# Remaining decays of x taken from the running sums, and the decayed keys turned by VectorE and placed by ScalarE

## The chip, the cores and the metric

One core of one Trainium2 chip. The metric is the device time in microseconds of one execution of the whole program; a kernel's time is the median of its runs.

## What is computed

Two transformer blocks in float32 on 256 tokens of width 2048. The change lies in the second block, in the gated linear attention (GLA) of the 256 tokens of x: two chunks of 128 tokens, four heads, two directions. Cut to what matters (the backward direction runs the same scan on flipped tensors):

```python
def gla_scan(q, k, v, log_a, s0):
    def step(s, inp):
        qc, kc, vc, gc = inp
        b = jnp.cumsum(gc, axis=2)
        b_last = b[:, :, -1:, :]
        rel = jnp.where(tri, b[:, :, :, None, :] - b[:, :, None, :, :], -jnp.inf)
        scores = jnp.einsum('bhid,bhjd,bhijd->bhij', qc, kc, jnp.exp(rel))
        o = jnp.einsum('bhij,bhje->bhie', scores, vc) + jnp.einsum('bhid,bhde->bhie', qc * jnp.exp(b), s)
        s = jnp.exp(b_last[:, :, 0, :, None]) * s + jnp.einsum('bhjd,bhje->bhde', kc * jnp.exp(b_last - b), vc)
```

`exp(b_last - b)` is the remaining decay: what each token's key still loses up to the end of its chunk. The last line needs it for x once per direction (chunk 0 forward, chunk 1 backward).

## The kernel before

**Stages.** The program is one long row of weight matmuls. Every stage reads its weights in chunks of 512 KB through a ring of four slots; a group of chunks makes 512 output columns for all 256 tokens by seven quarter products (Q1, Q2, Q6, Q7, Q5, Q3, Q4 in this order, `chunk`, L636) instead of eight. VectorE makes the sums of weight blocks that three of these need (`step_first` and `step_last`, L1098 to L1109), two chunks ahead of TensorE, and folds the finished products into the output (`gather_blocks`, L1131 to L1141). ScalarE copies product Q1 out first (`first_keep`, L2008).

**Order of the work.** Each engine runs its own list strictly in order; there is no scheduler. In the stage called mix (x times `w_in_2`, ten groups of four chunks) the table `MIX_BESIDE` says which small items each engine does beside or behind chunk (g, c). On TensorE the items of (g, c) stand behind that chunk's matmuls. On VectorE and ScalarE they stand in that chunk's place of the list; for an item `level`, VectorE's `level_open` stands ahead of the weight sums, `level_close` between their two halves, and ScalarE's two exponentials ahead of every other item of the place.

**The GLA of x in this stage.** `cum` (behind chunk (1, 3)): TensorE forms the running sums of the log decays with features on partitions, in PSUM banks 4 to 7 (L942), and ScalarE keeps them in `b_t` (L2377). `q_turn` and `q_place` ((2, 0)): VectorE transposes q in 32x32 blocks (L1190) and ScalarE puts the blocks where they belong in 16 copies (L2045), after which features stand on partitions. `rem` ((2, 1)): TensorE multiplies a triangle of ones by the log decays `la` with tokens on partitions (L949, banks 6 and 7), one product per direction, and ScalarE takes the exponential into `qe` (L2395). `kdec` ((2, 2)): VectorE multiplies `qe` by `k_tok`, the keys with tokens on partitions (L1687). `upd` ((4, 0) and (4, 2)): TensorE multiplies these decayed keys by the values (L960).

**Levels.** The scores inside a chunk of tokens are built in eight levels (`level`, n, l). For each, VectorE subtracts a reference from `b_t` into `e_buf` (L1608, `level_open`), ScalarE takes two exponentials of `e_buf` (L2345; the first half is for keys, the second for queries), GpSimd multiplies the keys (L2720) and VectorE the queries (L1623, `level_close`), and TensorE multiplies the two (L977). Level (0, 0) stands at (2, 2), level (0, 1) at (2, 3).

**Waits that matter.** TensorE begins a level's matmuls when `lv_k` and `lv_q` say that both factors are there. A new group writes the accumulators of the group before, so its first chunk waits in `product_free`:

```python
freed = {Q2: 1, Q7: 3, Q3: 4}
if j in freed:
    pe.wait_ge(s["acc_free"], 4 * before + freed[j])
```

that is, Q2 waits for the first of the gather's four adds, Q7 for the third, Q3 for the fourth; Q1 waits for ScalarE's copy. GpSimd's two loads of modulation weights (`mod_loads(2)`, L2595) overwrite the triangle `tri`, and so wait for its last reader.

Of the kernel before, what the change touches and what calls it, by code (L numbers as in the profile page):

```python
# [10 lines left out]
ALU = mybir.AluOpType  # L11
# [4 lines left out]
P = 128  # L16
# [127 lines left out]
def build(nc, a, out):  # L144
    with ExitStack() as ctx:
# [71 lines left out]
        def act_pair(at):  # L217
# [86 lines left out]
            "forms_ffn2", "forms_h", "forms_h2", "forms_hx", "forms_m", "forms_mix", "forms_w2", "den_ready", "x_first", "w_first", "sums_first", "gates_squashed",  # L304
            "g_opened", "gate_loaded", "gate_ready", "gate_stored", "hidden_done", "job_acc", "half_done", "kdec_ready", "kt_kept", "la_done", "la_exp", "la_ready",
            "levels_loaded", "lv_diff", "lv_done", "lv_exp_k", "lv_exp_q", "lv_k", "lv_q", "lv_taken", "masks_loaded", "max_ready",
# [16 lines left out]
        def ktiles(w):  # L323
# [35 lines left out]
                      (1, 0): [("la", 1), ("k_turn",)], (1, 1): [("k_place",), ("la_end", 1)],  # L359
                      (1, 3): [("gather", 1), ("cum",)], (2, 0): [("q_turn",), ("q_place",)], (2, 1): [("rem", 0), ("rem", 1)],  # L360
                      (2, 2): [("level", 0, 0), ("kdec", 0), ("kdec", 1)],
                      (2, 3): [("level", 0, 1), ("gather", 2)], 
# [27 lines left out]
        def level_of(items):  # L390
# [3 lines left out]
        TURN0 = {"heads": 0, "probs": 7, "merged": 15, "ffn": 19, "up": 23, "ctx": 45, "mix2": 49, "ws": 53, "k": 54, "q": 55,  # L394
                 "y0": 56, "u0": 57, "y1": 58, "u1": 59, "ffn2": 58, "up2": 62}
        PLACE0 = {"heads": 0, "probs": 7, "merged": 15, "ffn": 19, "ctx": 23, "mix2": 27, "ffn2": 29}
# [177 lines left out]
        def _(pe):  # L574
# [338 lines left out]
            for g, c, items in beside(MIX_BESIDE, 10):  # L913
# [3 lines left out]
                for item in items:  # L917
# [19 lines left out]
                    elif item[0] == "cum":  # L937
# [7 lines left out]
                        mm.then_inc(s["cum_done"], 1)  # L945
                    elif item[0] == "rem":
                        r = item[1]
                        pe.wait_ge(s["cum_kept"], 1)
                        mm = pe.matmul(PS[:, 6 + r, :], tri[:, 2 + r, :], la[:, r, r, :], start=True, stop=True)  # L949
                        mm.then_inc(s["rem_done"], 1)  # L950
                    elif item[0] == "upd":
                        r = item[1]
                        pe.wait_ge(s["kdec_ready"], 3 + r)
                        kept_all(pe, G0["mix"] + VV_GROUP + 1)
                        if r == 0:
                            pe.wait_ge(s["rem_exp"], 3)
                        else:
                            pe.wait_ge(s["state_ready"], 3)
                        for hd in range(GH):
                            mm = pe.matmul(PS[:, 6 + hd // 2, (hd % 2) * T:(hd % 2) * T + T],  # L960
                                           qe[:, r, hd * P:(hd + 1) * P], vv[:, r, hd * T:(hd + 1) * T],
                                           start=True, stop=True)
# [109 lines left out]
        def _(ve):  # L1072
# [539 lines left out]
            def level_close(n, l):  # L1612
                take(lv)
                if lv >= 2:
                    ve.wait_ge(s["lv_done"], lv - 1)
                if lv == 0:
                    ve.wait_ge(s["rem_done"], 3)
                    ve.wait_ge(s["q_kept"], 1)
                if l < 7:
                    size = LEVELS[l]  # L1620
                    ve.wait_ge(s["lv_exp_q"], lv + 1 - n)
                    for half in range(2):
                        op = ve.tensor_tensor(block_half(ql[:, lv % 2, :], size, half),  # L1623
                                              token_half(q_t, n, size, half),
                                              block_half(e_buf[:, 1 - half, :], size, half), ALU.mult)
                    op.then_inc(s["lv_q"], 1)
                else:
                    ve.tensor_scalar(ql[:, lv % 2, :].rearrange("p (h i) -> p h i", i=P),
                                     q_t[:, :, n * P:(n + 1) * P], 2.0, None, ALU.mult).then_inc(s["lv_q"], 1)
# [22 lines left out]
            for g, c, items in beside(MIX_BESIDE, 10):  # L1652
# [8 lines left out]
                for item in items:  # L1661
# [22 lines left out]
                    elif item[0] == "kdec":  # L1684
                        r = item[1]
                        ve.wait_ge(s["rem_exp"], 2 + r)
                        ve.tensor_tensor(qe[:, r, :], qe[:, r, :], k_tok[:, r, :], ALU.mult)\  # L1687
                            .then_inc(s["kdec_ready"], 1)
                        if r == 1:
                            ve.memset(s_t[:], 0.0)  # L1690
                    elif item[0] == "wsum_take":
# [307 lines left out]
        def _(act):  # L1999
# [338 lines left out]
            for g, c, items in beside(MIX_BESIDE, 10):  # L2338
# [21 lines left out]
                for item in items:  # L2360
# [31 lines left out]
                    elif item[0] == "rem":  # L2392
                        r = item[1]
                        act.wait_ge(s["rem_done"], 2 + r)
                        act.activation(qe[:, r, :], PS[:, 6 + r, :], ACT.Exp).then_inc(s["rem_exp"], 1)  # L2395
                    elif item[0] == "ws_place":
# [108 lines left out]
        def _(pool):  # L2505
# [177 lines left out]
            for row in range(0, P, 32):  # L2683
# [19 lines left out]
                .then_inc(s["ws_spread"], 16)  # L2703
            pool.wait_ge(s["rem_done"], 3)
            mod_loads(2)
# [94 lines left out]
```

## Time and profile before

| | |
|---|---|
| median of 3 runs | 2707.28 us (2707.27 to 2708.39) |
| the profiled execution | 2707.41 us, of which the span is 2705.6 us |
| TensorE matmul (PE) | 2693.7 us busy, 100% of the span |
| TensorE weight load (PEld) | 1725.2 us, 64% |
| VectorE (DVE) | 2108.5 us, 78% |
| ScalarE (ACT) | 861.7 us, 32% |
| GpSimd (POOL) | 315.0 us, 12% |
| mean granted TensorE clock | 0.999 |

The span runs from the first to the last recorded work; 1.8 us of the execution lie around it. A busy share says how long an engine had an instruction in hand, over the whole program; what one place is worth is read from the order of start times there. All times below are counted from the start of the span.

### The profile page before, as it was taken

To read this page: it belongs to the slowest core of one execution; us is meant where nothing else is said; L and a number is where in the kernel's file an instruction comes from. 1 tells how busy PE (TensorE), PEld (TensorE's weight loads), DVE (VectorE), ACT (ScalarE), POOL (GpSimd) and SP (SyncE) were. 2 spreads that over 40 slices of the span, in tenths; PEclk is the share of its full clock that TensorE was granted. 3 is DMA by queue.
4 is the path that set the end of the run, shared out by engine and by line. 5 is a ranking of instruction groups with operands and counts; after the bars stand their busy time and mean duration, and the time that the engine had idled before them with its cause. 6 is when DMAs were issued, how large, how long until landed. Compare 5 with 4: busy or idle time off the path is not lost.

```text
span 2705.6 us, 27692 instructions
## 1 busy us (share of the span) xinstructions
PE 2693.7 (100%) x9684; PEld 1725.2 (64%) x9684; DVE 2108.5 (78%) x3066; ACT 861.7 (32%) x1986; POOL 315.0 (12%) x500
## 2 busy tenths in 40 slices
PE   9999999999999999999999999999999999999998
PEld 8888888886444444444447888888444444444487
DVE  7988887987999999998887677886866667664444
ACT  2455655332453534530036442331321211111000
POOL 2112231000101111010101012100010010100000
PEclk9999999999999999999999999999999999999999
DMA  8888777677666667668775655554576676656554
GB/s 279 246 264 255 250 236 232 206 235 237 218 221 219 214 218 221 221 233 275 259 273 167 172 171 141 148 186 157 172 223 219 214 221 217 187 164 202 174 175 132
DMA packets 277660, 571.88 MB, mean 211 GB/s; under 512 B 26056, under 2 KB 27420, under 8 KB 277008
## 3 DMA queue, kind: packets, MB, share of 16 engines
q1 hardware_dynamic: 244384, 460.05, 54.3%
q0 software_dynamic: 32704, 109.73, 12.5%
q8 instruction: 76, 1.25, 0.2%
q14 instruction: 64, 0.52, 0.1%
q10 hardware_dynamic: 432, 0.34, 0.0%
HBM read 565.91 MB, written 4.11 MB: 211 GB/s over the span
## 4 chain that ended last, share of the span: by engine, by line
PE 77%; issue 20%; DVE 1%; POOL 1%; POOLq 1%; DMA 0%; DVEq 0%; ACT 0%; ACTq 0%
PE PS L651 44%; PE PS L636 30%; PE PS L665 0%; DMA ring<-in_w_branch_a 0%; PE PS L924 0%; PE PS L774 0%; PE PS L800 0%; PE PS L977 0%; PE PS L722 0%; POOLq L2583 0%; POOL mem L2584 0%; PE PS L779 0%; POOLq L2581 0%; POOL small L2711 0%; PE PS L696 0%
## 5 line engine op out<-in xcount | busy, mean ns | idle before, releaser
L1098 DVE TENSOR_TENSOR sums<-ring 128x512 f32<-128x512 f32 x429 | 299.8, 699 | 411.6 <-PE PS L651 260.3
L651 PE MATMUL PS<-sums,mem 128*128 128x512 f32 x1100 | 561.5, 592 | 0.0
L636 PE MATMUL PS<-ring,mem 128*128 128x256 f32 x1936 | 543.8, 380 | 0.1
L636 PE MATMUL PS<-sums,mem 128*128 128x256 f32 x1792 | 533.0, 379 | 0.0
L651 PE MATMUL PS<-ring,act_t 128*128 128x512 f32 x1056 | 511.0, 592 | 1.4 <-issue 1.0
L651 PE MATMUL PS<-ring,mem 128*128 128x512 f32 x880 | 438.6, 592 | 0.0
L636 PEld LDWEIGHTS PS<-ring,mem 128*128 128x128 f32 x1936 | 365.9, 190 | 52.1 <-issue 2.1
L651 PEld LDWEIGHTS PS<-sums,mem 128*128 128x128 f32 x1100 | 209.0, 190 | 263.1 <-issue 262.8
L636 PEld LDWEIGHTS PS<-sums,mem 128*128 128x128 f32 x1792 | 340.5, 190 | 46.3
L651 PEld LDWEIGHTS PS<-ring,act_t 128*128 128x128 f32 x1056 | 200.1, 190 | 251.2 <-issue 246.6
L2008 ACT COPY first_q<-PS 128x256 f32<-128x256 f32 (+1 forms) x73 | 32.5, 445 | 1010.5 <-PE PS L651 669.0
L2043 ACT COPY mem<-mem 32x256 f32<-32x256 f32 (+1 forms) x784 | 313.4, 400 | 123.2 <-DVE mem L1935 84.8
L1109 DVE TENSOR_TENSOR sums<-sums,ring 128x512 f32<-128x512 f32 x429 | 302.1, 704 | 14.9
L1231 DVE SCALAR_TENSOR_TENSOR mem<-mem,small 128x1024 f32<-128x1024 f32 x240 | 302.0, 1279 | 8.6 <-DMA mem<-in_w_mod 8.5
L1107 DVE TENSOR_TENSOR sums<-sums,ring 128x512 f32<-128x512 f32 x429 | 302.0, 704 | 0.0
L1099 DVE TENSOR_TENSOR ring<-ring 128x512 f32<-128x512 f32 x431 | 300.8, 698 | 0.0
L651 PEld LDWEIGHTS PS<-ring,mem 128*128 128x128 f32 x880 | 167.0, 190 | 209.6 <-issue 208.3
L2595 POOL DMA_DIRECT2D mem<-in_w_mod x192 | 103.8, 541 | 1438.9 <-DVE mem L1231 1241.3
L636 PE MATMUL PS<-ring,act_t 128*128 128x256 f32 x976 | 265.1, 379 | 0.0
L636 PEld LDWEIGHTS PS<-ring,act_t 128*128 128x128 f32 x976 | 184.7, 190 | 26.8 <-issue 1.4
L651 PE MATMUL PS<-sums,act_t 128*128 128x512 f32 x352 | 179.8, 592 | 0.1
L651 PEld LDWEIGHTS PS<-sums,act_t 128*128 128x128 f32 x352 | 66.8, 190 | 84.6 <-issue 84.6
(305 smaller groups left out, 1935.3 us busy)
## 6 DMA issues: line engine op xcount, KB each, us to landing
ring<-in_w_in SPq DMA_DIRECT2D x240, 512.0 KB, 4.1
mem<-in_w_mod POOLq DMA_DIRECT2D x192, 512.0 KB, 4.7
ring<-in_w_up SPq DMA_DIRECT2D x176, 512.0 KB, 4.4
ring<-in_w_ffn_in SPq DMA_DIRECT2D x176, 512.0 KB, 4.6
ring<-in_w_down SPq DMA_DIRECT2D x88, 512.0 KB, 4.9
ring<-in_w_ffn_out SPq DMA_DIRECT2D x88, 512.0 KB, 3.8
ring<-in_w_out SPq DMA_DIRECT2D x64, 512.0 KB, 3.8
ring<-in_w_branch_a SPq DMA_DIRECT2D x16, 512.0 KB, 4.3
```

Source lines behind the costliest of these rows:

```text
L636: mm = pe.matmul(product(g, j), of(j, 2 * (c if part is None else part) + q), weights(j, n, q), start=lead and opens, stop=tail, skip_grou ...
L651: mm = pe.matmul(product(g, j), of(j, c), weight[j], start=lead, stop=tail, skip_group_check=True)
L1098: ve.tensor_tensor(one, b11, b12, ADD).then_inc(s["sums_ready"], 1)
L1099: ve.tensor_tensor(b12, b22, b12, ADD)
L1107: ve.tensor_tensor(two, one, b22, ADD).then_inc(s["sums_ready"], 1)
L1109: ve.tensor_tensor(three, two, b21, ADD).then_inc(s["sums_ready"], 1)
L1231: op = ve.scalar_tensor_tensor(acc[which], wm[:, h % 2, :], col, acc[which], MUL, ADD)
L2008: act.copy(to, product(g, Q1)).then_inc(s["first_kept"], 1)
L2043: act.copy(to, from_[:, :, 0:tiles, b_, :])
L2595: pool.dma_start(wm[:, h % 2], w_mod[:, kt, col:col + 2 * CN]).then_inc(wm_loaded[h % 2], 16)
```

## The change

TensorE no longer makes the remaining sums. Since the running sums and their total are already in `b_t` (the total is the column of the last token, or of the first for the backward direction), ScalarE takes `exp(total - running sum)` from there, head by head, with the total as the bias. This leaves the remaining decays with features on partitions, so VectorE multiplies them by `k_t`, the keys in that layout. `upd` needs tokens on partitions, so VectorE then transposes the decayed keys in 32x32 blocks and ScalarE places the blocks, in 16 copies, into `k_tok`. `upd` reads `k_tok`. The three other waits for `rem_done` now wait for `cum_done`. The counters of block turns behind this one move on by one.

```diff
-                      (1, 3): [("gather", 1), ("cum",)], (2, 0): [("q_turn",), ("q_place",)], (2, 1): [("rem", 0), ("rem", 1)],
-                      (2, 2): [("level", 0, 0), ("kdec", 0), ("kdec", 1)],
+                      (1, 3): [("gather", 1), ("cum",)], (2, 0): [("q_turn",), ("q_place",)], (2, 1): [("rem",)],
+                      (2, 2): [("level", 0, 0), ("kdec",), ("kdec_place",)],
...
-                    elif item[0] == "rem":
-                        r = item[1]
-                        pe.wait_ge(s["cum_kept"], 1)
-                        mm = pe.matmul(PS[:, 6 + r, :], tri[:, 2 + r, :], la[:, r, r, :], start=True, stop=True)
-                        mm.then_inc(s["rem_done"], 1)
                     elif item[0] == "upd":
                         r = item[1]
-                        pe.wait_ge(s["kdec_ready"], 3 + r)
+                        pe.wait_ge(s["kdec_placed"], 1)
...
-                            pe.wait_ge(s["rem_exp"], 3)
+                            pe.wait_ge(s["cum_kept"], 1)
...
-                                           qe[:, r, hd * P:(hd + 1) * P], vv[:, r, hd * T:(hd + 1) * T],
+                                           k_tok[:, r, hd * P:(hd + 1) * P], vv[:, r, hd * T:(hd + 1) * T],
...
                 if lv == 0:
-                    ve.wait_ge(s["rem_done"], 3)
+                    ve.wait_ge(s["cum_done"], 1)
...
                     elif item[0] == "kdec":
-                        r = item[1]
-                        ve.wait_ge(s["rem_exp"], 2 + r)
-                        ve.tensor_tensor(qe[:, r, :], qe[:, r, :], k_tok[:, r, :], ALU.mult)\
-                            .then_inc(s["kdec_ready"], 1)
-                        if r == 1:
-                            ve.memset(s_t[:], 0.0)
+                        ve.wait_ge(s["rem_exp"], 2)
+                        for r in range(2):
+                            part = qe[:, r, :].rearrange("p (h i) -> p h i", i=P)
+                            ve.tensor_tensor(part, part, k_t[:, :, r * P:(r + 1) * P], ALU.mult)
+                        flat = qe.rearrange("p r f -> p (r f)")
+                        turn_in_blocks(flat, flat)
+                        ve.memset(s_t[:], 0.0)
...
                     elif item[0] == "rem":
-                        r = item[1]
-                        act.wait_ge(s["rem_done"], 2 + r)
-                        act.activation(qe[:, r, :], PS[:, 6 + r, :], ACT.Exp).then_inc(s["rem_exp"], 1)
+                        act.wait_ge(s["cum_kept"], 1)
+                        for r in range(2):
+                            edge = HD - 1 if r == 0 else 0
+                            for hd in range(GH):
+                                whole = b_t[:, r, r, hd * P + edge:hd * P + edge + 1]
+                                op = act.activation(qe[:, r, hd * P:(hd + 1) * P], b_t[:, r, r, hd * P:(hd + 1) * P],
+                                                    ACT.Exp, bias=whole, scale=-1.0)
+                        op.then_inc(s["rem_exp"], 1)
+                    elif item[0] == "kdec_place":
+                        turned(act, "kdec", 0)
+                        for a_ in range(4):
+                            for b_ in range(4):
+                                from_ = qe[32 * a_:32 * a_ + 32].rearrange("p r (h b c) -> p r h b c", b=4, c=32)
+                                to = k_tok[32 * b_:32 * b_ + 32].rearrange("p r (h d) -> p r h d", d=P)
+                                act.copy(to[:, :, :, 32 * a_:32 * a_ + 32], from_[:, :, :, b_, :])
+                        act.drain().then_inc(s["kdec_placed"], 1)
...
-            pool.wait_ge(s["rem_done"], 3)
+            pool.wait_ge(s["cum_done"], 1)
             mod_loads(2)
```

Where this moves instructions, first ScalarE at (2, 0) to (2, 3), from the placing of q to the copy of Q1 of group 2, before:

```order
L2045 ACTIVATE mem<-mem 32x2x4x32 [waits blocks_turned]
L2045 ACTIVATE mem<-mem 32x2x4x32 x15
L2395 ACT_TABLE_LOAD
L2395 ACTIVATE mem<-PS 128x512 [waits rem_done] x2
L2345 ACTIVATE mem<-mem 128x2x4x64 [waits lv_diff]
L2345 ACTIVATE mem<-mem 128x2x4x64
L2345 ACTIVATE mem<-mem 128x2x8x32 [waits lv_diff]
L2345 ACTIVATE mem<-mem 128x2x8x32
L2008 COPY first_q<-PS 128x256 [waits acc_free,acc_done]
```

and with the change, whose line numbers differ a little (L2342 is the exponential of a level, L2404 the copies of `kdec_place`):

```order
L2042 ACTIVATE mem<-mem 32x2x4x32 [waits blocks_turned]
L2042 ACTIVATE mem<-mem 32x2x4x32 x15
L2395 ACT_TABLE_LOAD
L2395 ACTIVATE mem<-mem 128x128 [waits cum_kept]
L2395 ACTIVATE mem<-mem 128x128 x7
L2342 ACTIVATE mem<-mem 128x2x4x64 [waits lv_diff]
L2342 ACTIVATE mem<-mem 128x2x4x64
L2404 COPY mem<-mem 32x8x32 [waits blocks_turned]
L2404 COPY mem<-mem 32x8x32 x15
L2342 ACTIVATE mem<-mem 128x2x8x32 [waits lv_diff]
L2342 ACTIVATE mem<-mem 128x2x8x32
L2005 COPY first_q<-PS 128x256 [waits acc_free,acc_done]
```

The 16 copies now stand between the exponentials of level (0, 0) and those of level (0, 1).

Second, VectorE from `level_close` of level (0, 0) to `level_close` of level (0, 1), before:

```order
L1623 TENSOR_TENSOR mem<-mem 128x4x64 [waits lv_exp_q,q_kept,rem_done]
L1623 TENSOR_TENSOR mem<-mem 128x4x64
L1107 TENSOR_TENSOR sums<-sums,ring 128x512 [waits sums_ready]
L1109 TENSOR_TENSOR sums<-sums,ring 128x512 [waits sums_ready]
L1687 TENSOR_TENSOR mem<-mem 128x512 [waits rem_exp] x2
L1690 MEMSET mem 128x512
L1608 TENSOR_TENSOR mem<-mem 128x512 [waits lv_k]
```

and with the change:

```order
L1619 TENSOR_TENSOR mem<-mem 128x4x64 [waits lv_exp_q,q_kept,cum_done]
L1619 TENSOR_TENSOR mem<-mem 128x4x64
L1103 TENSOR_TENSOR sums<-sums,ring 128x512 [waits sums_ready]
L1105 TENSOR_TENSOR sums<-sums,ring 128x512 [waits sums_ready]
L1684 TENSOR_TENSOR mem<-mem 128x512 [waits rem_exp]
L1684 TENSOR_TENSOR mem<-mem 128x512
L1186 STREAM_TRANSPOSE mem<-mem 128x1024
L1687 MEMSET mem 128x512
L1604 TENSOR_TENSOR mem<-mem 128x512 [waits lv_k]
```

The transposition is new, behind the two products and ahead of `level_open` of level (0, 1).

## Rows read from the trace of the kernel before

**Rows 1.** The page: the span, and TensorE's busy time in it.
```profile
span 2705.6 us, 27692 instructions
...
PE 2693.7 (100%) x9684; PEld 1725.2 (64%) x9684; DVE 2108.5 (78%) x3066; ACT 861.7 (32%) x1986; POOL 315.0 (12%) x500
```

**Rows 2.** Windows: stretch, its length, busy us per engine, granted clock, DMA share, GB/s.
```profile
1576.00:1582.00 6.00, 6.00 (x33) 5.39 (x33) 2.38 (x3) 4.87 (x9) 0.00 (x0) 1.00 0.20 50
```

**Rows 3.** Timeline of PE: start, us, engine, line, operation, count: the removed products.
```profile
1588.91 1.88 PE L949 MATMUL PS<-mem 128*128 128x512 f32 x4
1590.63 1.03 PE L636 MATMUL PS<-ring,mem 128*128 128x256 f32 x4
```

**Rows 4.** Timeline of ACT, chunks (2, 0) to (2, 3); in brackets idle and releaser.
```profile
1578.92 6.79 ACT L2045 ACTIVATE mem<-mem 32x256 f32<-32x256 f32 x16
1585.84 1.28 ACT L2395 ACT_TABLE_LOAD   x1
1590.83 0.60 ACT L2395 ACTIVATE mem<-PS 128x512 f32<-128x512 f32 x1 [0.26 <-PE PS L949]
1591.45 1.15 ACT L2345 ACTIVATE mem<-mem 128x512 f32<-128x512 f32 x2
1598.57 1.15 ACT L2345 ACTIVATE mem<-mem 128x512 f32<-128x512 f32 x2 [5.97 <-DVE mem L1608]
```

**Rows 5.** Groups by line and shape on ACT: count, busy us, mean ns, idle before.
```profile
L2144 ACT ACTIVATE mem<-mem,small 128x256 f32<-128x256 f32 x32 | 15.9, 498 | 31.5 <-DVE small L1359 31.5
...
L2423 ACT ACTIVATE mem<-mem 128x512 f32<-128x512 f32 x20 | 12.6, 631 | 36.6 <-DVE mem L1141 35.0 <-DVE mem L1849 0.3
...
L2423 ACT ACTIVATE mem<-mem 128x256 f32<-128x256 f32 x8 | 3.3, 417 | 12.6 <-DVE mem L1837 5.7 <-DVE mem L1820 3.5 <-DVE mem L1827 1.8
```

**Rows 6.** Timeline of ACT: 16 placing copies in another place of the program.
```profile
1474.85 6.60 ACT L2043 COPY mem<-mem 32x256 f32<-32x256 f32 x16
```

**Rows 7.** Timeline of DVE, chunks (2, 0) to (2, 3) and the gather of group 2.
```profile
1577.27 1.25 DVE L1190 STREAM_TRANSPOSE mem<-mem 128x1024 f32<-128x1024 f32 x1
...
1589.79 0.69 DVE L1099 TENSOR_TENSOR ring<-ring 128x512 f32<-128x512 f32 x1
1592.73 1.36 DVE L1623 TENSOR_TENSOR mem<-mem 128x256 f32<-128x256 f32 x2 [2.26 <-ACT mem L2345]
...
1595.34 1.28 DVE L1687 TENSOR_TENSOR mem<-mem 128x512 f32<-128x512 f32 x2
...
1599.75 1.72 DVE L1623 TENSOR_TENSOR mem<-mem 128x256 f32<-128x256 f32 x2
...
1602.96 0.69 DVE L1131 TENSOR_TENSOR mem<-PS,first_q 128x512 f32<-128x512 f32 x1 [0.16 <-PE PS L636]
...
1604.26 0.69 DVE L1137 TENSOR_TENSOR mem<-PS,mem 128x512 f32<-128x512 f32 x1
```

**Rows 8.** Timeline of PE: level (0, 1), then Q1 and Q2, and Q7, of chunk (3, 0).
```profile
1603.62 0.46 PE L977 MATMUL PS<-mem 128*32 128x32 f32 x32
1604.01 1.13 PE L636 MATMUL PS<-ring,mem 128*128 128x256 f32 x4
...
1605.41 0.59 PE L636 MATMUL PS<-ring,mem 128*128 128x256 f32 x2
```

**Rows 9.** Timeline of POOL: the two loads that wait for the triangle's last reader.
```profile
1591.09 1.06 POOL L2595 DMA_DIRECT2D mem<-in_w_mod  x2 [45.41 <-PE PS L949]
```

**Rows 10.** Windows of the program's end, columns as in rows 2: the granted clock.
```profile
2697.00:2698.00 1.00, 0.81 (x4) 0.38 (x2) 0.16 (x2) 0.03 (x1) 0.19 (x1) 1.00 0.80 324
...
2700.00:2701.00 1.00, 0.00 (x0) 0.00 (x0) 1.00 (x1) 0.00 (x0) 0.00 (x0) 0.64 0.00 0
```

**Rows 11.** Timeline of PE: matmuls of ones, at the start and at a late place.
```profile
1.42 3.36 PE L722 MATMUL PS<-ones 128*128 128x128 f32 x14 [1.42 <-POOLq L2602]
...
7.13 1.05 PE L665 MATMUL PS<-ring,act_t 128*128 128x256 f32 x4
...
1896.08 3.58 PE L722 MATMUL PS<-ones 128*128 128x128 f32 x30
```

More of the change, by code:

```diff
@@ L304, in build @@
             "forms_ffn2", "forms_h", "forms_h2", "forms_hx", "forms_m", "forms_mix", "forms_w2", "den_ready", "x_first", "w_first", "sums_first", "gates_squashed",
-            "g_opened", "gate_loaded", "gate_ready", "gate_stored", "hidden_done", "job_acc", "half_done", "kdec_ready", "kt_kept", "la_done", "la_exp", "la_ready",
+            "g_opened", "gate_loaded", "gate_ready", "gate_stored", "hidden_done", "job_acc", "half_done", "kdec_placed", "kdec_ready", "kt_kept", "la_done", "la_exp", "la_ready",
             "levels_loaded", "lv_diff", "lv_done", "lv_exp_k", "lv_exp_q", "lv_k", "lv_q", "lv_taken", "masks_loaded", "max_ready",
@@ L394, in build @@
         TURN0 = {"heads": 0, "probs": 7, "merged": 15, "ffn": 19, "up": 23, "ctx": 45, "mix2": 49, "ws": 53, "k": 54, "q": 55,
-                 "y0": 56, "u0": 57, "y1": 58, "u1": 59, "ffn2": 58, "up2": 62}
+                 "kdec": 56, "y0": 57, "u0": 58, "y1": 59, "u1": 60, "ffn2": 59,
+                 "up2": 63}
         PLACE0 = {"heads": 0, "probs": 7, "merged": 15, "ffn": 19, "ctx": 23, "mix2": 27, "ffn2": 29}
```

## The prediction

> **What bounds the kernel now.** I read the page first: TensorE is busy 2693.7 of 2705.6 us [rows 1], so the kernel is one row of matmuls, and only two things change its time: matmuls that leave that row, and gaps that open in it. Hence the second view, the timelines of four engines around the change, chunks (2, 0) to (3, 0) of the stage mix. In all of these TensorE stands still nowhere; its neighbours have room, for instance 6.00 us busy in a stretch where VectorE works 2.38 us and the DMA queues 0.20 of the time [rows 2]. The question is whether the neighbours, with the work they are given, still deliver before TensorE asks.
>
> **What is removed.** The two products are four instructions, started at 1588.91; the next chunk starts at 1590.63 [rows 3]. TensorE's row gets shorter by 1.72 us. It has been waiting for nothing here, so that all of it counts: from here on TensorE asks for everything 1.72 us earlier.
>
> **ScalarE's new exponentials.** ScalarE is done with the table load at 1585.84 + 1.28 = 1587.12 and then waited for the products; its two exponentials ended at 1590.83 + 0.60 = 1591.43 [rows 4]. Now it can go on at 1587.12, since the running sums are there since before q was placed. The trace has no 128x128 exponential with a bias column from SBUF. The nearest is one of 128x256 with such a bias, 498 ns; 256 columns less cost 631 - 417 = 214 ns, so 128 less cost 107, and one takes about 0.39 us [rows 5]. Two large exponentials in a row take 1.15 us [rows 4] where one such takes 0.63, so the start of the second hides 0.11; eight take between 7 x 0.28 + 0.39 = 2.4 and 8 x 0.39 = 3.1 us, and no more than 8 x 0.50 = 4.0 if they cost what the 256 wide one does. I take 2.5, nearest to the pair that does overlap: they end at 1589.6, 1.8 us earlier than before. The exponentials of level (0, 0) follow (1.15 us) to 1590.8, and VectorE can open `level_close` 0.13 us later, at 1590.9, where it did at 1592.73 [rows 7]. Its own half of weight sums ends at 1590.48 [rows 7], so it couldn't have started much earlier.
>
> **VectorE.** From the start of `level_close` to that of `kdec` it took 1595.34 - 1592.73 = 2.61 us, and the two products 1.28 [rows 7]; they now read one strided operand, which I price at nothing, as the level products read strided ones too. So the products end at 1590.9 + 3.9 = 1594.8. A drain and the transposition (1.25 us by the one for q [rows 7]) bring it to 1596.15. VectorE has been ahead by then, and the clearing of `s_t` and the opening of level (0, 1) come about when they did. What VectorE gets more is thus covered; uncovered, it would be 1.3 us.
>
> **ScalarE's placing, and the wait that it makes.** Sixteen copies took 6.60 us elsewhere [rows 6]. With 0.05 to 0.1 us for the wake-up they run from 1596.2 to 1602.8. Behind them in ScalarE's list stand the exponentials of level (0, 1), which ran at 1598.57 [rows 4]. They now start at 1602.9, 4.3 us later. Two things hang on them. From their start to the end of the query product that TensorE needs it was 1599.75 + 1.72 - 1598.57 = 2.90 us [rows 4, 7]: now 1605.8. TensorE was ready for this level at 1603.62 [rows 8] and now is at 1601.90. **It waits 3.95 us**, until 1605.85.
>
> Next, the gather of group 2 stands on VectorE behind `level_close`. Before, VectorE came to it 1602.80 - 1601.47 = 1.33 us after that and had 0.16 us to wait for TensorE [rows 7]; with its drain I count 1.4: start 1607.2, first add done 1607.9, third add 1604.26 + 0.69 - 1602.96 = 1.99 us after the start, at 1609.2. TensorE gets through the level (1604.01 - 1603.62 = 0.39 [rows 8]) and Q1 (two instructions of 256 columns, like one of the removed 512 wide ones: 1.72 / 4 = 0.43) by 1606.7, waits 1.2 us for the first add before Q2, does Q2 and Q6 and waits again for the third: Q7 starts at 1609.25, where it did at 1605.41 [rows 8]. **Together 3.84 us later than before**, the saved 1.72 already taken off (3.95 + 1.2 + 0.4 of waits). After that every engine is late by the same amount, and the levels that follow have as much room as they had.
>
> **Edits that I price at nothing.** GpSimd's two loads of modulation weights went out at 1591.09, on the removed products [rows 9], and can now go right after the running sums, near 1577. The weight ring shares the DMA engines, yet in that stretch they are used 0.20 of the time [rows 2]; 1 MB there delays a chunk by a few us at most, and the sums are made two chunks, 12 us, ahead. Nobody reads these loads in this stage. `upd` reads another buffer of the same shape, five chunks later, when the placing is long done.
>
> **The clock.** Before, TensorE never stood still this long between matmuls: of 11.9 us without one [rows 1], 1.42 lie ahead of the first [rows 11] and 7.79 behind the last [rows 10], so 2.7 in all between. At the end of the program one sees what follows: its last matmul ends at 2697.81, and the granted clock, 1.00 in that stretch, is 0.64 on the mean from 2700 to 2701 [rows 10], so it went from the upper level (1.00, 2.4 GHz) to the lower (0.5, 1.2 GHz) near 2700.3, when the engine had stood for some 2.5 us. A wait of 3.95 us is longer. What a low clock costs is seen at the start: 14 matmuls of ones take 3.36 us, where 30 of the same take 3.58 later; by 7.13 the weight matmuls have their normal pace [rows 11]. Much of it is hidden here: at half speed the level and Q1 take 1.64 us instead of 0.82 and still end before the first add (1607.5 against 1607.9). After that half speed costs 0.4 us for Q2 and Q6, and 0.5 us for each further us. 
>
> **The sum.** 2707.41 (the profiled execution: its span and the 1.8 us around it) + 3.84 + 0.7 = **2711.9 us**, 0.17% above the median of 2707.28 (the profiled execution is 0.13 us above that). Bounds: the chain can begin 0.4 us earlier (VectorE free at 1590.48), the copies take 0.2 less and the clock nothing: 2710.4 or, with a wake-up hidden, 2710; exponentials at 4.0 us and the clock at 1.5 give 2707.4 + 3.84 + 1.5 + 1.5 = 2714.2.
>
> **Rivals.**
> - *A slow restart (slower than can be mistaken).* Place: TensorE at level (0, 1) and chunk (3, 0). Mechanism: the wait drops the clock and the waits of the gather that follow keep it from rising. Point: 0.2%, about what a measurement of this kernel can tell from no change, is 5.4 us, so 1.6 us above the 3.84; that needs half speed until about 1612, 6 us after the restart. For: the start of the program, where it was low from 1.42 to near 7 [rows 11]. Against: it is the upper end there too, and half of the time is hidden. Time 2713 to 2714.5. Dearer exponentials lead to the same place. Chance 0.23.
> - *No wait: the placing is hidden.* Place: ScalarE at (2, 2). Then 1.72 us are gained, 2705.7 us. It needs the exponentials of level (0, 1) by 1599.0, so all 16 copies before that, so a start at 1592.4, when VectorE hasn't begun the products. For: ScalarE stood idle 5.97 us there [rows 4]; against: the idle time lies ahead of what has to be placed. Chance 0.05.
> - *The early loads collide.* The change does what it says, yet the 1 MB of modulation weights delays the ring's chunk that VectorE sums for (2, 3), and TensorE waits at a chunk too: 1 to 3 us more, 2713 to 2715. Against: the idle queues [rows 2]. Chance 0.04.
>
> **How the numbers follow.** The forecast has 0.68. Its own range, 2710 to 2713, I widen by a part of the slow restart to **2709.6 to 2714.2**; left out are the hidden placing, the worst of the rest and my own slips on the low side. Faster by over 0.2% (below 2701.9) would take more than the whole removed work: 0.01. Slower by over 0.2% (above 2712.7): the slow restart, nearly all of it, and part of the collision: 0.24. Within: 0.75.
>
> **What would show it.** Right: TensorE's four instructions are gone; L2395 has eight instructions of 0.39 us ending near 1589.6; ScalarE copies from 1596.2 to 1602.8 with the exponentials of level (0, 1) right behind; a gap of 4 us on TensorE ahead of the second level, put down to VectorE's query product, and a second of about 1 us behind Q1 of chunk (3, 0); a granted clock below 1.00 shortly after. Wrong: no gap there (the forecast falls, 2705.7), a gap at another place, or exponentials that take over 0.5 us each.

## The result and the profile after

The kernel with the change takes 2712.82 us (median of 14 runs, 2712.27 to 2714.19), the one before 2707.72 (14 runs beside them, 2706.71 to 2708.39). The ratio is 1.0019, with a 95% interval of 1.0012 to 1.0026: 5.1 us slower, just inside the 0.2% within which the prediction speaks of no change; the interval reaches past it. The forecast was 2711.9, its range 2709.6 to 2714.2.

The profiled execution of after is the slowest of its 14 (2714.19 us, 1.4 above the median). It stands 6.8 us above the profiled one of before; the two spans, 2712.4 and 2705.6, say the same. Of the page, the first lines, which answer to [rows 1]:

```profile
span 2712.4 us, 27709 instructions
...
PE 2695.0 (99%) x9680; PEld 1725.7 (64%) x9680; DVE 2109.2 (78%) x3067; ACT 869.1 (32%) x2008; POOL 314.8 (12%) x500
```

TensorE's four instructions are gone (9684 to 9680), ScalarE has 22 more. TensorE is busy 1.3 us longer although it has less to do: a first sign that some of its work ran at a lower clock. ScalarE's timeline over chunks (2, 1) to (2, 3), which answers to [rows 4]:

```profile
1585.59 1.28 ACT L2395 ACT_TABLE_LOAD   x1
1586.89 2.45 ACT L2395 ACTIVATE mem<-mem 128x128 f32<-128x128 f32 x8
1589.24 1.13 ACT L2342 ACTIVATE mem<-mem 128x512 f32<-128x512 f32 x2
1595.84 6.61 ACT L2404 COPY mem<-mem 32x256 f32<-32x256 f32 x16 [5.47 <-DVE mem L1186]
1602.55 1.15 ACT L2342 ACTIVATE mem<-mem 128x512 f32<-128x512 f32 x2
```

The copies wait for VectorE's transposition (L1186), and the exponentials of level (0, 1), which started at 1598.57, start at 1602.55, right behind the copies. What this does to VectorE ([rows 7]):

```profile
1594.56 1.25 DVE L1186 STREAM_TRANSPOSE mem<-mem 128x1024 f32<-128x1024 f32 x1
...
1603.73 1.39 DVE L1619 TENSOR_TENSOR mem<-mem 128x256 f32<-128x256 f32 x2 [4.80 <-ACT mem L2342]
...
1606.96 0.69 DVE L1127 TENSOR_TENSOR mem<-PS,first_q 128x512 f32<-128x512 f32 x1 [0.51 <-issue]
...
1608.26 0.69 DVE L1133 TENSOR_TENSOR mem<-PS,mem 128x512 f32<-128x512 f32 x1
```

and to TensorE ([rows 8]):

```profile
1601.13 0.59 PE L637 MATMUL PS<-sums,mem 128*128 128x256 f32 x2
1605.18 0.46 PE L973 MATMUL PS<-mem 128*32 128x32 f32 x32 [3.45 <-DVE mem L1619]
1605.57 0.70 PE L637 MATMUL PS<-ring,mem 128*128 128x256 f32 x2
1607.71 1.22 PE L637 MATMUL PS<-ring,mem 128*128 128x256 f32 x2 [1.45 <-DVE mem L1127]
1608.72 1.06 PE L637 MATMUL PS<-sums,mem 128*128 128x256 f32 x2
```

It waits 3.45 us ahead of level (0, 1), for VectorE's query product, and 1.45 us ahead of Q2, for the first add of the gather. The level (0.46 us) and Q1 (0.70) between the two waits have their normal length; from Q2 on, a pair of matmuls takes 1.06 us where it takes 0.59. The windows of this stretch (columns as in [rows 2]) give the clock:

```profile
1605.00:1606.00 1.00, 0.82 (x34) 0.65 (x34) 0.97 (x3) 0.00 (x0) 0.00 (x0) 1.00 0.00 0
1606.00:1607.00 1.00, 0.26 (x2) 0.00 (x0) 0.49 (x2) 0.00 (x0) 0.00 (x0) 0.81 0.00 0
1607.00:1608.00 1.00, 0.29 (x1) 0.29 (x2) 0.91 (x2) 0.00 (x0) 0.00 (x0) 0.50 0.03 8
...
1612.00:1613.00 1.00, 1.00 (x4) 0.73 (x4) 0.91 (x3) 0.00 (x0) 0.00 (x0) 0.50 0.00 0
1613.00:1614.00 1.00, 1.00 (x5) 0.86 (x4) 0.65 (x2) 0.32 (x1) 0.00 (x0) 0.78 0.00 0
```

The granted clock is still at the upper level (1.00, 2.4 GHz) when TensorE resumes, and at the lower (0.50, 1.2 GHz) from 1607 to 1613, most of which TensorE works through without a gap. The mean granted clock of the whole execution is 0.998 in all 14 runs of after, and 0.999 or 1.000 in every run of the other kernels for which it is listed, before among them: the fall is not peculiar to the profiled run.

The rows also show a third, smaller loss, at level (0, 6), 50 us later:

```profile
1657.39 0.46 PE L973 MATMUL PS<-mem 128*32 128x32 f32 x32 [0.66 <-DVE mem L1619]
```

Before that VectorE waits for a chunk of weights. Here SP's queue had put out an 8 KB store (L529, `store_gate`) that took 13.1 us to land, with weight chunks behind it:

```profile
1645.53 0.69 DVE L1094 TENSOR_TENSOR sums<-ring 128x512 f32<-128x512 f32 x1 [4.68 <-DMA ring<-in_w_in]
```

The kernel before has the same store. VectorE waits 2.37 us there for the same chunk, and 2.05 us for the next (0.85 in after); its query product then ends at 1650.47, 0.11 us ahead of TensorE at 1650.58, so that TensorE waits for nothing.

To set profiles beside each other I count from the start of the `cum` products, the last place that the change doesn't touch; that start itself lies anywhere from 1572.5 to 1573.4 in the profiles of this study, which is scatter from earlier in the program. In us from there, the starts of three levels:

| kernel | level (0, 1) | level (0, 5) | level (0, 6) |
|---|---|---|---|
| before | 30.36 | 70.69 | 77.32 |
| after | 32.18 | 77.04 | 84.39 |
| ones_in_gap | 32.22 | 74.66 | 81.29 |
| place_later | 28.65 | 70.20 | 77.28 |
| place_halves | 28.86 | 73.02 | 80.62 |
| halves_ones | 28.87 | 71.34 | 77.97 |
| later_with_products | 30.37 | 70.70 | 78.27 |

### The profile page after: what moved, and what is told of

Same layout as the page of the kernel before. It is cut to its first block, busy times and chain, and to the rows that moved or that the text cites. A ratio compares the mean times of both kernels' runs of the same rounds, so it can differ in the third digit from the quotient of the medians.

```text
span 2712.4 us, 27709 instructions
## 1 busy us (share of the span) xinstructions
PE 2695.0 (99%) x9680; PEld 1725.7 (64%) x9680; DVE 2109.2 (78%) x3067; ACT 869.1 (32%) x2008; POOL 314.8 (12%) x500
## 3 DMA queue, kind: packets, MB, share of 16 engines
q8 instruction: 76, 1.25, 0.2%
## 4 chain that ended last, share of the span: by engine, by line
PE 76%; issue 20%; DVE 1%; ACT 1%; POOL 1%; POOLq 1%; DMA 0%; DVEq 0%; ACTq 0%
PE PS L652 44%; PE PS L637 30%; PE PS L666 0%; DMA ring<-in_w_in 0%; PE PS L801 0%; PE PS L925 0%; PE PS L775 0%; ACT mem L2042 0%; ACT mem L2404 0%; DVE mem L1619 0%; PE PS L723 0%; PE PS L806 0%; PE PS L780 0%; POOL small L2721 0%; PE PS L973 0%
```

## The experiments

The theory to be tested was the **wait chain**: 16 copies ahead of level (0, 1)'s exponentials make TensorE wait, and the lower clock that follows adds to it. Its rivals: the early loads of modulation weights take bandwidth, or VectorE's added transposition costs time by itself.

**place_later** puts the copies behind the exponentials, and nothing else:

```diff
-                      (2, 2): [("level", 0, 0), ("kdec",), ("kdec_place",)],
-                      (2, 3): [("level", 0, 1), ("gather", 2)], 
+                      (2, 2): [("level", 0, 0), ("kdec",)],
+                      (2, 3): [("level", 0, 1), ("kdec_place",), ("gather", 2)], 
```

> The 16 placing copies stand one place later in ScalarE's list, behind the exponentials of level (0, 1) and the copy of Q1; VectorE's part of the change stays. My theory (the copies block the exponentials behind them): both waits of TensorE go, the clock stays up, and only the saving of 1.72 us is left: 2707.7 - 1.7 = 2706.0 us. Rival (VectorE's transposition, ahead of the opening of level (0, 1), is what makes it late): TensorE still waits some us ahead of that level, about 2710 us. Rival (the early loads of modulation weights, or the exponentials): no change against the changed kernel, 2712.8 us.

Measured: 2707.3 us (11 runs, 2706.16 to 2707.84) beside 2707.7 (33 runs) of before; ratio 0.9998 [0.9990, 1.0007]. The 5.1 us are gone, with the early loads and all the rest of the change still in place. But the 2706.0 of the theory is missed by 1.3 us: the kernel is no faster than before. TensorE's timeline of it, level (0, 1) and the first matmuls of chunk (3, 0):

```profile
1601.38 0.46 PE L973 MATMUL PS<-mem 128*32 128x32 f32 x32
1601.77 0.70 PE L637 MATMUL PS<-ring,mem 128*128 128x256 f32 x2
1602.99 0.70 PE L637 MATMUL PS<-ring,mem 128*128 128x256 f32 x2 [0.52 <-DVE mem L1127]
...
1604.28 0.70 PE L637 MATMUL PS<-ring,mem 128*128 128x256 f32 x2 [0.17 <-DVE mem L1133]
```

Level (0, 1) now comes 1.71 us earlier than before (28.65 against 30.36), which is the whole of the removed products. But by level (0, 5) only 0.49 of it is left: the other 1.22 us is lost here, ahead of Q2 and Q7, where TensorE waits for VectorE's gather. Where nothing waits, Q2 starts 0.43 us after Q1 and Q7 0.86 after Q2 (the prediction's distance for two instructions, and twice that); here it is 1.22 and 1.29, so 0.79 + 0.43 = 1.22 us late. (The brackets give less, 0.52 and 0.17, since they count from the recorded end of the pair before; in an unbroken row a pair starts ahead of that end, 0.43 us after the start of one that lasts 0.59.) From the query product of level (0, 0) on, VectorE works without a pause of 0.1 us to the end of its sums, at 1601.73; the gather follows 0.51 us later, a break that the profile puts down to no other engine:

```profile
1601.04 0.69 DVE L1105 TENSOR_TENSOR sums<-sums,ring 128x512 f32<-128x512 f32 x1
1602.24 0.69 DVE L1127 TENSOR_TENSOR mem<-PS,first_q 128x512 f32<-128x512 f32 x1 [0.51 <-issue]
```

**place_halves** leaves eight copies ahead of the exponentials and puts eight behind:

```diff
-                      (2, 2): [("level", 0, 0), ("kdec",), ("kdec_place",)],
-                      (2, 3): [("level", 0, 1), ("gather", 2)], 
+                      (2, 2): [("level", 0, 0), ("kdec",), ("kdec_place", 0, 2)],
+                      (2, 3): [("level", 0, 1), ("kdec_place", 2, 4), ("gather", 2)], 
...
-                        for a_ in range(4):
+                        for a_ in range(lo, hi):
```

> Half of the copies (8) stay ahead of level (0, 1), the other 8 go behind. My theory: the wait ahead of the level shrinks by 8 x 0.41 = 3.3 us, from the 4.0 of the changed kernel's trace to 0.7; behind Q1 of the next chunk 1.2 to 1.4 us stay, since the gather still follows on VectorE; the clock does not fall. TensorE is later than before by 0.55 us: 2708.3 us. Rival (the number of copies does not matter, the wait comes from VectorE): still about 2710 us or more.

Measured: 2709.8 us (2707.62 to 2710.86) beside the same 2707.7; ratio 1.0006 [0.9997, 1.0015]. That is more than the 2708.3 of the theory, and near the rival's 2710; the runs spread over 3.2 us. The trace excludes the rival's wait ahead of the level, and shows something else. TensorE:

```profile
1601.38 0.46 PE L973 MATMUL PS<-mem 128*32 128x32 f32 x32
...
1603.91 0.70 PE L637 MATMUL PS<-ring,mem 128*128 128x256 f32 x2 [1.44 <-DVE mem L1127]
...
1605.20 1.00 PE L637 MATMUL PS<-ring,mem 128*128 128x256 f32 x2 [0.16 <-DVE mem L1133]
```

and the windows:

```profile
1604.00:1605.00 1.00, 1.00 (x4) 0.58 (x4) 0.91 (x2) 0.00 (x0) 0.00 (x0) 1.00 0.28 102
1605.00:1606.00 1.00, 0.84 (x4) 0.64 (x4) 0.91 (x3) 0.00 (x0) 0.00 (x0) 0.73 0.00 0
1606.00:1607.00 1.00, 1.00 (x4) 0.82 (x3) 1.00 (x2) 0.00 (x0) 0.00 (x0) 0.50 0.00 0
...
1608.00:1609.00 1.00, 1.00 (x4) 0.78 (x4) 0.91 (x2) 0.00 (x0) 0.00 (x0) 0.56 0.00 0
```

Level (0, 1) has no wait to speak of; one wait of 1.44 us is left (and one of 0.16 behind it), and the clock falls all the same, for some 3 us.

**halves_ones** asks whether that is the whole of the miss. It fills the 1.44 us of place_halves with products of ones that nothing reads:

```diff
                         mm = pe.matmul(product(g, j), of(j, 2 * (c if part is None else part) + q), weights(j, n, q),
                                        start=lead and opens, stop=tail, skip_group_check=True)
+                        if lead and j == Q1 and g == G0["mix"] + 3:
+                            turns_of_ones(5, 7)
```

> place_halves (eight of the sixteen placing copies ahead of level (0,1)'s exponentials, eight behind) with 10 extra products of the matrix of ones on TensorE behind the first gather multiplication of group 2's lead chunk, some 0.6 us of work whose results nothing uses, in the stretch in which place_halves' TensorE waited 1.44 us and the clock fell. If place_halves' miss (2709.8 where 2708.3 was expected) is the clock's, the clock stays at 1.00 through this stretch and the time comes to 2708.0 to 2708.6, with a narrower spread than place_halves had. If the miss is anything else, TensorE's wait for instance moving the weights' transfers, the time stays at 2709.8 or, with the added work, goes to 2710.4.

Measured: 2707.66 us (2707.24 to 2708.18) beside 2707.15 (15 runs); ratio 1.0001 [0.9992, 1.0010]. More work, less time, and a spread of 0.9 us instead of 3.2. The theory had 0.3 to 0.9 us above before (2708.0 to 2708.6 against 2707.7), and it is 0.5. The ten products take 1.28 us, not some 0.6.

```profile
1602.57 0.70 PE L637 MATMUL PS<-ring,mem 128*128 128x256 f32 x2
1603.10 1.28 PE L725 MATMUL PS<-ones 128*128 128x128 f32 x10
1604.71 0.70 PE L637 MATMUL PS<-ring,mem 128*128 128x256 f32 x2 [0.33 <-DVE mem L1129]
```

Q2 comes 2.53 us after level (0, 1) here (1604.71 - 1602.18) and in place_halves (1603.91 - 1601.38): the products of ones move nothing. But from level (0, 1) to (0, 5) it is 42.47 us against 44.16. The 1.69 us between are the clock's, which these windows of halves_ones show at 1.00:

```profile
1605.00:1606.00 1.00, 0.84 (x4) 0.39 (x3) 0.86 (x2) 0.00 (x0) 0.00 (x0) 1.00 0.06 21
1606.00:1607.00 1.00, 0.99 (x5) 0.89 (x6) 0.95 (x2) 0.00 (x0) 0.00 (x0) 1.00 0.00 0
```

**ones_in_gap** does the same for the change itself: its wait of 3.45 us is filled with products of ones, and the waits for VectorE stay.

```diff
                     elif item[0] == "level":
+                        if lv == 1:
+                            pe.wait_ge(s["cum_kept"], 1)
+                            turns_of_ones(16, 7)
                         pe.wait_ge(s["lv_q"], lv + 1)
```

> The changed kernel with 16 products of ones (128x128, results unused) on TensorE behind chunk (2, 3), which take about 3.8 us of its wait of 4.0. My theory (wait 3.84 us net, and the rest is the clock): the clock stays at 1.00, the two waits keep their ends, and the time is 2707.7 + 3.8 = 2711.5, with a narrower spread than the changed kernel's 2712.3 to 2714.2. Rival (the clock costs nothing that counts, all of it is the wait): 2712.8 us as with the change.

Measured: 2710.94 us (2710.83 to 2711.11) beside 2707.7; ratio 1.0012 [1.0003, 1.0021]. TensorE:

```profile
1601.54 3.73 PE L723 MATMUL PS<-ones 128*128 128x128 f32 x32
1605.20 0.46 PE L976 MATMUL PS<-mem 128*32 128x32 f32 x32
...
1607.70 0.70 PE L637 MATMUL PS<-ring,mem 128*128 128x256 f32 x2 [1.41 <-DVE mem L1130]
```

and the windows:

```profile
1604.00:1608.00 4.00, 2.59 (x47) 2.02 (x46) 3.36 (x6) 0.00 (x0) 0.83 (x1) 1.00 0.19 74
1608.00:1612.00 4.00, 3.83 (x18) 3.05 (x17) 3.78 (x7) 0.00 (x0) 0.00 (x0) 1.00 0.00 0
```

Level (0, 1) and Q2 start at the same times as in after, to 0.02 us, so the waits are the same; the granted clock is 1.00 in each stretch of 4 us from 1600 to 1616. This separates the two parts of the loss. Waits: level (0, 5) comes 74.66 - 70.69 = 3.97 us later than before. Clock: from level (0, 1) to (0, 5) it is 42.44 us here and 44.86 in after, 2.42 more. In medians, after stands 2712.82 - 2710.94 = 1.9 us above ones_in_gap; that holds the clock and also what late weights add in after (0.66 us in its profile, none here), which medians can't separate. The waits are less in medians than in profiles, too: 2710.94 - 2707.7 = 3.24 us, 0.6 below the theory's 3.8. The runs of before beside it spread over 1.8 us; what makes up the 0.7 us between 3.97 and 3.24 is not shown. And the wait of 1.41 us ahead of Q2 is as long as the one that the fall follows in place_halves (1.44), yet none follows it here.

**later_with_products** gives place_later two products of the size of the removed ones at (2, 1), into the same banks; nothing reads them.

```diff
+                    elif item[0] == "rem":
+                        pe.wait_ge(s["cum_kept"], 1)
+                        for r in range(2):
+                            pe.matmul(PS[:, 6 + r, :], ones[:], x_tok[:, r, 0:CN], start=True, stop=True)
```

> As place_later, with two 512 wide products put back on TensorE where the removed ones stood (of x and ones, results unused). My theory: everything else of the change is hidden, so this is the time of before within 0.3 us, 2707.7, and 1.7 us above place_later. Rival (the change costs hidden work elsewhere): slower than before by more than 0.5 us.

Measured: 2707.64 us (2707.4 to 2708.52) beside 2707.7; ratio 1.0001 [0.9992, 1.0010]. Levels (0, 1) and (0, 5) come when they did before, to 0.01 us (the table). With TensorE's row as long as before, everything else that the change adds is hidden up to there, the early loads included; at level (0, 6) this profile is 0.95 us late (see turned_early_gate). The kernel lies only 0.3 us above place_later, not 1.7, since place_later had not kept the saving.

**turned_early** removes the second loss, by moving VectorE's part of the work to chunk (2, 0), where [rows 7] have room between the transposition of q and the weight sums; the exponentials go ahead of the placing of q.

```diff
-                      (1, 3): [("gather", 1), ("cum",)], (2, 0): [("q_turn",), ("q_place",)], (2, 1): [("rem",)],
-                      (2, 2): [("level", 0, 0), ("kdec",), ("kdec_place",)],
-                      (2, 3): [("level", 0, 1), ("gather", 2)], 
+                      (1, 3): [("gather", 1), ("cum",)], (2, 0): [("q_turn",), ("rem",), ("q_place",), ("kdec",)],
+                      (2, 2): [("level", 0, 0)],
+                      (2, 3): [("level", 0, 1), ("kdec_place",), ("gather", 2)], 
...
                         ve.wait_ge(s["rem_exp"], 2)
+                        ve.wait_ge(s["kt_kept"], 1)
```

> The exponentials of the remaining decays stand ahead of the placing of q on ScalarE, the products and the transposition of the keys in VectorE's idle time of chunk (2, 0) to (2, 1), and the copies behind level (0, 1) as in place_later. Theory A (what place_later did not gain went to VectorE: the transposition, 1.25 us, delays the gather of group 2, behind which TensorE waited 0.5 + 0.2 us and lost 1.2): now the gather is in time and the saving of 1.7 us stays, but for what the store of the gate takes: 2706.0 to 2706.4 us. Theory B (the saving is lost behind, at the slow store of the gate in (4, 0) to (4, 2), whatever happens ahead of it): 2707.3 us as place_later.

Measured: 2705.5 us (2705.23 to 2705.88) beside 2707.12 (33 runs, 2706.7 to 2708.96); ratio 0.9994 [0.9985, 1.0003]. All 11 runs lie below all 33 of before, by 1.6 us in the medians, and 1.72 is what the removed products took. Theory A had 1.3 to 1.7 below before. In the profile of turned_early, levels (0, 1) and (0, 5) start 28.65 and 68.99 us after `cum`, both 1.7 us earlier than before. So in these runs this version is faster than both kernels, though by less than 0.2%, and the 95% interval still reaches 1. Its gather waits for TensorE again, as it did before:

```profile
1583.60 1.25 DVE L1186 STREAM_TRANSPOSE mem<-mem 128x1024 f32<-128x1024 f32 x1
...
1599.90 0.69 DVE L1127 TENSOR_TENSOR mem<-PS,first_q 128x512 f32<-128x512 f32 x1 [0.78 <-PE PS L637]
```

What moved is VectorE's two products (1.28 us) together with the transposition. That the transposition alone makes up the loss of place_later follows from its size, 1.25 us against 1.22, and not from a run.

**turned_early_placed_first** asks whether the copies may then stand ahead of level (0, 1) after all: turned_early with `("kdec_place",)` back at (2, 2).

> As turned_early, but the 16 copies stand where the change put them, ahead of the exponentials of level (0, 1). My theory (the copies cost because they can begin only when the keys are turned, at 1596): now they can begin at 1590.4 and end at 1597.0, before these exponentials are due, so no wait: 2706.0 to 2706.4 us as turned_early. Rival (copies ahead of these exponentials cost in any case): above 2709 us.

Measured: 2705.4 us (2705.24 to 2706.51) beside 2707.12; ratio 0.9994 [0.9985, 1.0003]. ScalarE's timeline:

```profile
1590.48 6.60 ACT L2405 COPY mem<-mem 32x256 f32<-32x256 f32 x16
1597.18 1.15 ACT L2343 ACTIVATE mem<-mem 128x512 f32<-128x512 f32 x2
```

The place in the list was not the harm by itself. It was the place together with a late start: the same copies, begun 5.4 us earlier than in after (1590.48 against 1595.84), let the level's exponentials start at 1597.18, and TensorE doesn't wait for level (0, 1).

**turned_early_gate and before_gate** test the late weights at level (0, 6). In turned_early and in before, the 8 KB store goes out after group 8 of the weights instead of group 4.

```diff
-                if g == 4:
+                if g == 8:
                     store_gate(0)
```

> As turned_early, with the slow store of the gate (8 KB in single elements, 13 us, in the queue of the weights) four groups later, behind the levels. Theory A: 0 to 0.4 us below turned_early, 2705.9 us, and narrower. Theory B: the whole saving shows only here, 2706.0, 1.3 below turned_early.

> The kernel before with the store of the gate four groups later. If late weights behind this store cost TensorE something in part of the runs of the kernel before: 0.2 to 0.6 us below it, 2707.2, with a narrower spread. If not: 2707.7 us.

Measured: turned_early_gate 2705.25 us (2704.88 to 2705.8), before_gate 2707.21 (2706.83 to 2707.45), both beside 2707.12 of before; ratios 0.9993 [0.9984, 1.0002] and 1.0000 [0.9991, 1.0009]. The wait at level (0, 6), 0.4 us in turned_early's profile, is in neither profile. The medians of turned_early and turned_early_gate differ by 0.25 us, with overlapping runs, which does not settle that the move is worth anything; before gains nothing (the expected 2707.2 is met in the number only, as the runs of before beside it stand at 2707.12). Whether the change brings this wait about is not shown either: with the store in its old place, six of the eight profiles with the change have it, and the one of before does not, by 0.11 us.

## Why the prediction was right, and where it wasn't

**The forecast's class and range held, by a little.** Slower, within 0.2% and inside the range; yet 0.9 us above the forecast. It is 0.1 above the 2712.7 that the prediction names as the line to slower by over 0.2%, which goes by a median of 2707.28; by the 2707.72 of the runs beside it the line lies at 2713.1. In medians the 0.9 us come apart like this: before stood 0.3 us above the 2707.41 of the sum, the waits were 3.24 us for 3.84 (ones_in_gap), and the clock, together with the late weights, 1.9 for 0.7. So two misses partly cancel, and that the time came so near is in part luck. The lower bound is also added up wrong: 2707.41 + 3.84 - 0.4 - 0.2 is 2710.65, not 2710.4.

**Right: the removed products, ScalarE's exponentials and copies.** The products were worth 1.71 us wherever nothing waits (28.65 against 30.36 in place_later), against 1.72 forecast. The eight exponentials take 2.45 us, 388 ns each, against 2.5 and 390. Adding the 0.26 us by which after is early at `cum`, they end at 1589.6, the copies run from 1596.1 to 1602.7 and the level's exponentials start at 1602.8: forecast 1589.6, 1596.2, 1602.8 and 1602.9.

**Right: the chain of waits.** Forecast 3.95, 1.2 and 0.4 us less 1.72, together 3.84; measured, with the clock kept up, 3.97 (ones_in_gap). The parts, by distances of starts as in place_later: level (0, 1) 32.22 - 28.65 = 3.57 us late, Q2 another 1.68 (1607.70 - 1605.59 - 0.43), Q7 another 0.43. The level came 0.4 us earlier than forecast, since the query product took 1.39 us and not 1.72, and the wait at Q2 is longer by as much. The first add ends at 1607.9 (with the 0.26), as forecast. What fixes the sum is VectorE's arrival at the gather, and that came out right by two misses that cancel: the product ended 0.4 us earlier, and the gather began 1.84 us behind it, where the forecast had 1.4.

**Mis-sized: the clock, 0.7 us.** I had put its cost between 0 and 1.5; in the profiled execution it is 2.42. Two steps failed. I let the fall come inside the wait, so that the slow level and Q1 would be hidden by the wait for the first add ("Much of it is hidden here"). In fact the level and Q1 ran at full speed, and the clock fell in 1606 to 1607, when nothing of the slow stretch was left to hide but Q2 and Q6. And I let it rise 3 to 6 us after the wait, which no row within the program gave; it rose in 1613 to 1614, 8 us after the level began. The price follows from these rows: half speed from Q2 at 1607.71 to a rise near 1613.4 (0.78 on the mean in that us) costs 2.9 us, of which the 0.43 that Q7 waits in ones_in_gap is hidden; 2.4 are left. The start of the program, from which I read the low clock and its length, shows only the pace: the granted clock there is listed as 1.00 in each us from 1 to 8, though 14 products of ones take nearly as long as 30 later [rows 11], so that it doesn't tell how long a low clock lasts. The Trainium skill (TensorE: Matmul & The Clock Gate, Part 1: The HAM clock gate (the "warmup" mystery)) says that the lower speed is the default and that activity lifts it; this trace agrees, as the lower speed follows the stands (0.50 from 1607 to 1613) and stays away where the longer one is filled with work (1.00 in ones_in_gap).

**The rival that was nearest.** The slow restart, at 2713 to 2714.5 with a chance of 0.23, needed half speed until about 1612 and was in fact what the profiled execution shows (2714.19, until 1613). The median lies between it and the forecast.

**Right only because the forecast's wait came: "What VectorE gets more is thus covered".** In after, VectorE stands 4.80 us ahead of the query product, so its transposition costs nothing there. Take the wait away and it is uncovered: place_later loses 1.22 us at the gather, nearly the 1.25 of the transposition and the 1.3 that I gave for it uncovered. That is why place_later only ties with before. The early loads cost nothing that shows up to level (0, 5), as I had priced them (later_with_products).

**Not foreseen: late weights at level (0, 6)**, 0.66 us in after's profile and 0 to 0.9 in the others. The profiled times add up: 2707.41 + 3.97 of waits + 2.42 of clock + 0.66 of late weights - 0.26 of the earlier start = 2714.20, measured 2714.19. What makes TensorE wait there in one execution and not in another is open: the slow store stands in the same place in before, in whose profile TensorE doesn't wait. That moving the store removes the wait was seen in two profiles, not in medians.

## What to carry to other kernels

A copy chain put into an in-order engine's list is priced by what stands behind it: move it behind the work that the bounding engine asks for next, or start it early enough to be through by then; both took the loss away here. When a wait on the bounding engine goes, look at once for the work that it covered. And price a stall of TensorE by its length plus the slow matmuls behind it, which in the profile of after cost 2.4 us on top of 4.0 (in medians 1.9, late weights included, on top of 3.2).

## What the runs showed of the hardware

- The granted clock can fall after a stall, when work has begun again. In after TensorE stood 3.45 us, worked for a us at 1.00, waited 1.45 us, and the clock was 0.81 in the second of these waits and 0.50 for the 6 us that followed, most of it spent at work. Which of the two stands brings the fall is not shown: with the first one filled it stays away.
- Shorter stands can do it as well: in place_halves a wait of 1.44 us, with work at full speed on both sides of it, was followed by 0.73, 0.50, 0.50 and 0.56. This cost 1.69 us in its profiled run; its 11 runs spread over 3.2 us, and over 0.9 with the wait filled by ten products of ones. But a wait of 1.41 us in ones_in_gap was not followed by a fall. That the spread is in part the clock falling in some executions and not in others fits this; only one execution of each was profiled, and the mean clock of the others, 0.999 in all 11, is too coarse for a fall this short.
- Matmuls whose results nobody reads can thus pay: halves_ones does more work than place_halves and is 1.6 us faster, each against the runs of before beside it. Late weights at level (0, 6) are in this difference too (0.90 us in the profile of place_halves, none in the other); without them, from level (0, 1) to (0, 5), it is 1.69 us in the profiles.
- An 8 KB store took 13.1 us to land, three times as long as a 512 KB load of weights (4.0 us in the median of 240), and loads behind it in SP's queue came late.
